# A convolution block on eight Trainium2 cores: one gate projection moved from behind the norm's sums to ahead of them

## The chip, the cores and the metric

The kernel runs on the eight NeuronCores of one Trainium2 chip, cores 0 to 3 on one die and 4 to 7 on the other. Each core computes 256 of the 2048 tokens, with all the weights, and no core waits for another. The metric is the device time of the slowest core, in microseconds.

## The reference, cut to what matters

```python
def conformer_conv_mixer(h, w_in, w_dw, b_dw, ln_g, ln_b, w_out):
    u = h @ w_in                              # 1024 -> 3 * 2048
    a, b, gate = jnp.split(u, 3, axis=-1)
    v = a * jax.nn.sigmoid(b)
    v = causal_dwconv(v, w_dw) + b_dw         # 31 taps
    v = layernorm(v, ln_g, ln_b)              # over 2048 channels
    return (jax.nn.silu(v) * jax.nn.silu(gate)) @ w_out

x = x + conformer_conv_mixer(rmsnorm(x, norm_g), ...)
return rmsnorm(x, final_g)
```

SEQ = 2048, D_MODEL = 1024, D_INNER = 2048, float32, one layer. What matters here: the layer norm needs the sums over all 2048 channels of the convolved v, the gates need nothing of it, and the output projection needs both.

## The kernel before, in words

**Tiling.** Channels lie on partitions, in 16 blocks of 128; tokens are the free dimension (256, and 30 more ahead for the convolution). The input projection has 48 chunks of 128 output channels: for each block a chunk of a and one of b (286 columns), and a gate chunk (256 columns). Each goes to one of four PSUM banks, chunk i to bank i mod 4. `ORDER` lists them: pairs of blocks with one gate after each pair, so chunks 0 to 39, and then the eight gates left, chunks 40 to 47 (blocks 8 to 15).

**Full and split chunks.** `HOW` has a letter for each chunk. "f" is full: TensorE multiplies the float32 weights directly (`project`, L967, two matmul records for each of 8 slices of the contraction). The others are split: weights and activations are each a high part plus a low part, and TensorE makes three products in a faster format for each slice (L977: high times high, high times low, low times high). ScalarE makes the high part (`make_hi`, L469). The low part is made on VectorE ("v", L610), on POOL ("p", L854), or by DMA ("d"): ScalarE writes the negated high part (L472), and POOL issues a DMA that adds the weights from memory to it (`add_lo`, L865). `PREP[i]` is the step at which a chunk's parts are made; high and low parts live in five slots used in turn.

**Queues.** Raw weights have ten slots. SP loads chunk i when chunk i - 10 has given its slot back: a full chunk when TensorE is done with it, a split one when its low part (or its negative) is made. SP's queue is in order: the loads of chunks 48 to 59 (the output weights), then the final gain and the input rows, then chunks 60 to 63.

**The convolution.** For each pair of blocks the 31 taps are shared: ScalarE makes products (L516), POOL adds them (L877) and folds the halves (L881), VectorE does its own taps (L687) and merges both (L639). `ACT_UNTIL` and `DVE_UNTIL` say, as written-out tables, how far each engine is with this work at each of the 48 steps of the projection.

**The norm's sums.** For the first seven pairs VectorE adds up the values and squares beforehand; TensorE sums these totals over the partitions (`add_totals`, L993 and L994) and adds the last pair (`add_sums`, L1000 and L1004). The place in TensorE's queue is set by `LATE`: it projects chunks 0 to `N_IN - LATE - 1`, makes the sums, and then projects the last `LATE` chunks. With `LATE` = 3 these are 45 (full), 46 and 47 (split, low part on POOL). ScalarE goes by the same constant: it drains gate `N_IN - LATE - 1`, makes the last square, and leaves the drains of the late gates between the steps of the norm.

**Behind the sums.** ScalarE squares the mean, VectorE forms the variance, POOL takes the power -0.5 (L897), ScalarE puts the result on a diagonal, and TensorE spreads it over the partitions (`spread_rstd`, L941). `RSTD_AT` = (1, 4) puts this into the second late chunk, ahead of its fifth slice. Then the normalized blocks are made in groups of one or two: mean off (L780), scale (L785) on VectorE, swish (L579) on ScalarE, times the gate (L792) on VectorE, high part y_hi (L586) on ScalarE, low part y_lo (L799) on VectorE. Between these ScalarE drains a late gate (L490) behind each of the first groups, and both engines make the parts of the output weights.

**The output projection** (L1029) runs over 16 chunks of the contraction, each with 12 products of 512 columns into the four banks; chunk k needs y_lo of block k, and the banks must have been drained of gates 44 to 47. The residual, the final norm and the stores follow.

The constants and lines that the change touches, as the profile numbers them: `HOW`, `LATE`, POOL's loop over `make_lo` ahead of L897.

```python
for i in range(N_IN - LATE):        # TensorE
    project(i)
    ...
add_totals()
for p in range(TOTAL_PAIRS, PAIRS):
    add_sums(p)
for i in range(N_IN - LATE, N_IN):
    project(i)
```

Of the kernel before, what the change touches and what calls it, by code (L numbers as in the profile page):

```python
# [43 lines left out]
LAST_ODD_TAP = (DVE_TAPS[0] - 2) // 2 * 2 + 1  # L44
HEAD_SPLITS = 4
FIRST_SPLITS = 6
HOW = "fffpfvvvvdvdvfffpddfdfpfdffddvfdddffddffdfffffpp"
PREP = (0, 0, 0, 0, 0, 0, 4, 4, 4, 4, 6, 6, 6, 7, 9, 9, 10, 10, 13, 14, 14, 14, 15, 19, 20, 21, 21, 22, 22, 25, 25, 25, 29, 30, 30, 34, 34, 34, 34, 37, 37, 37, 41, 41, 43, 39, 40, 41)
YIELD_AT = (4, 5, 8, 9, 11, 12, 14, 15, 16, 17, 19, 20, 22, 23, 24, 25, 27, 28, 29, 30, 31, 35)
ACT_UNTIL = (0, 0, 5, 12, 22, 24, 24, 24, 29, 31, 34, 41, 54, 57, 58, 58, 67, 69, 78, 83, 89, 90, 97, 106, 108, 113, 119, 120, 124, 130, 142, 142, 149, 150, 155, 163, 174, 181, 190, 194, 207, 208, 208, 208, 208, 208, 208, 208)  # L50
DVE_UNTIL = (0, 0, 9, 16, 16, 34, 34, 34, 35, 49, 55, 64, 74, 76, 92, 97, 104, 115, 115, 128, 150, 159, 159, 159, 175, 185, 185, 185, 198, 201, 221, 236, 245, 247, 251, 266, 269, 274, 288, 296, 309, 314, 321, 324, 326, 329, 333, 334)
RAW, SPLIT, PROD, PACC, SQ, UBANKS = 10, 5, 4, 6, 4, 4
LATE = 3
RSTD_AT = (1, 4)
OUT_HEAD = 2
POOL_LO = 1
# [30 lines left out]

FULL = [i < N_IN and HOW[i] == "f" for i in range(N_ALL)]

# [4 lines left out]
def nth_split(i):  # L94

    return i - sum(FULL[:i])
# [4 lines left out]
def lo_engine(i):  # L101

    if i < N_IN:
        return {"v": "dve", "p": "pool", "d": "dma"}[HOW[i]]
    return "pool" if i < N_IN + POOL_LO else "dve"


def nth_lo(i):

    return sum(lo_engine(j) == lo_engine(i) for j in SPLIT_CHUNKS if j < i)  # L110
# [82 lines left out]
def lo_due(step):  # L193

    return HEAD_DVE + sum(PREP[j] <= step and j >= FIRST_SPLITS and not FULL[j] and lo_engine(j) == "dve" for j in range(N_IN - LATE))


def prepared_at(step):

    return [j for j in range(FIRST_SPLITS, N_IN - LATE) if PREP[j] == step and not FULL[j]]  # L200

# [32 lines left out]
def conv_block_kernel(nc, xT, x_rows, ident_in, vec_in, w_dw, final_g, w_in, w_out, out):  # L234
# [4 lines left out]
    with ctx:  # L239
# [65 lines left out]
        def part(t, n, size):  # L305
            return t[:, n * size:(n + 1) * size]
# [90 lines left out]
        def adds_through(p, j, side):  # L397

            return ADD_AT[p, j, side] + 1
# [12 lines left out]
        def source(i):  # L412
            if i < N_IN:
                kind, blk = ORDER[i]
                return w_in[kind * BLOCKS + blk]
            return w_out[i - N_IN]
# [46 lines left out]
        def _(act):  # L463
            def make_hi(i):
                if FULL[i]:
                    return
                wait_loaded(act, i)
                free_split_slot(act, i)
                nc.scalar.activation(part(w_hi, nth_split(i) % SPLIT, D), part(w_raw, i % RAW, D), ACT.Copy)\  # L469
                  .then_inc(hi_set, 1)  # L470
                if lo_engine(i) == "dma":
                    nc.scalar.activation(part(w_lo, nth_split(i) % SPLIT, D), part(w_raw, i % RAW, D), ACT.Copy,  # L472
                                         scale=-1.0).then_inc(neg_set, 1)
# [19 lines left out]
            def products(lo, hi):  # L493

                for r in range(lo, hi):
                    p, j, s = COUPLES[r // 2]
                    side = r % 2
                    c, k = 2 * p + s, 2 * j + side
                    if k == 0:
                        act.wait_ge(v_ready, c + 1)  # L500
                        if c >= PACC:

                            act.wait_ge(conv_done, c - PACC + 1)
                    if j == 0:
                        dst = part(pacc, c % PACC, 2 * TOK)
                    else:
                        fill = FILL_AT[p, j, s]
                        if side == 0 and fill >= PROD:
                            act.wait_ge(pool_added, adds_through(*FILLS[fill - PROD]))
                        dst = part(prod, fill % PROD, 2 * TOK)  # L510
                    dst = dst[:, side * TOK:(side + 1) * TOK]
                    if k == 0:
                        nc.scalar.activation(dst, tap(c, k), ACT.Identity, scale=weight(c, k), bias=bdw[:, c:c + 1])\
                          .then_inc(prod_ready, 1)
                    else:
                        nc.scalar.activation(dst, tap(c, k), ACT.Copy, scale=weight(c, k)).then_inc(prod_ready, 1)  # L516

            def square(p):
                wait_centered(act, p)
                if p >= SQ:  # L520
                    act.wait_ge(total_s_set, 2 * (p - SQ + 1))
                nc.scalar.activation(part(sq, p % SQ, 2 * TOK), part(conv, p, 2 * TOK), ACT.Square).then_inc(squared, 1)
# [18 lines left out]
            act.wait_ge(wdw_in, 16)  # L541
            for i in range(N_IN - LATE):
                if i:
# [7 lines left out]
                for p in range(PAIRS):  # L551
                    if SQUARE_STEP[p] == i:
                        square(p)
            products(ACT_UNTIL[N_IN - LATE - 1], 2 * len(COUPLES))
            for i in range(N_IN - LATE, N_IN):
                make_hi(i)
            drain(N_IN - LATE - 1)
            for p in range(PAIRS):
# [280 lines left out]
        @block.gpsimd  # L839
        def _(pool):  # L840
            pool.wait_ge(vec_in_sem, 16)
            for k in range(KD):
                if k % KX == 0:
                    pool.wait_ge(x_in[k // KX], 16)
                nc.gpsimd.tensor_scalar(part(xg, k, T), part(x_sb, k, T), nrm[:, k:k + 1], 1.0,
                                        op0=ALU.mult, op1=ALU.mult).then_inc(x_gained, 1)
            pool.wait_ge(const_set, 1)
            pool.wait_ge(x_eps_set, 1)
            nc.gpsimd.tensor_tensor(x_r, x_eps, half4[0:XC, 0:X_COLS], ALU.pow).then_inc(x_rstd, 1)

            def make_lo(i):
                pool.wait_ge(hi_set, nth_split(i) + 1)
                slot = nth_split(i) % SPLIT
                nc.gpsimd.tensor_tensor(part(w_lo, slot, D), part(w_raw, i % RAW, D), part(w_hi, slot, D).bitcast(f32),  # L854
                                        ALU.subtract).then_inc(pool_lo_set, 1)

            def add_lo(i):
                if FULL[i] or lo_engine(i) == "dve":
                    return
                if lo_engine(i) == "pool":  # L860
                    make_lo(i)
                    return
                pool.wait_ge(neg_set, nth_lo(i) + 1)
                slot = nth_split(i) % SPLIT
                pool.dma_start(part(w_lo, slot, D), source(i), accum_op=ALU.add).then_inc(lo_added[slot], 16)  # L865

            def add_products(lo, hi):

                for n in range(lo, hi):
                    p, j, side = ADD_ORDER[n]  # L870
                    total = part(pacc, (2 * p + side) % PACC, 2 * TOK)
                    if j < ADDS[p]:
                        pool.wait_ge(prod_ready, 2 * COUPLE_AT[p, j, side] + 2)
                        if j > 1:
                            pool.wait_ge(pool_added, adds_through(p, j - 1, side))
                        fill = FILL_AT[p, j, side]
                        nc.gpsimd.tensor_tensor(total, total, part(prod, fill % PROD, 2 * TOK), ALU.add)\  # L877
                          .then_inc(pool_added, 1)
                    else:
                        pool.wait_ge(pool_added, adds_through(p, ADDS[p] - 1, side))  # L880
                        nc.gpsimd.tensor_tensor(total[:, 0:TOK], total[:, 0:TOK], total[:, TOK:2 * TOK], ALU.add)\  # L881
                          .then_inc(pool_added, 1)

            pool.wait_ge(x_diag, X_COLS)
            for i in range(FIRST_SPLITS):
                add_lo(i)
            for i in range(N_IN):
                for j in prepared_at(i):
                    add_lo(j)
                if i in YIELD_AT:  # L890
                    pool.wait_ge(lo_set, lo_due(i))
                add_products(adds_ready(ACT_UNTIL[i - 1]) if i else 0, adds_ready(ACT_UNTIL[i]))
            add_products(adds_ready(ACT_UNTIL[N_IN - 1]), len(ADD_ORDER))
            for i in range(N_IN - LATE + 1, N_IN):
                make_lo(i)
            pool.wait_ge(v_eps_set, 1)
            nc.gpsimd.tensor_tensor(v_r, v_eps, half4[:, 0:TILES], ALU.pow).then_inc(v_rstd, 1)  # L897
            for i in range(N_IN, N_IN + POOL_LO):
                make_lo(i)
            for t in range(TILES):  # L900
                pool.wait_ge(row_eps_set, t + 1)
                nc.gpsimd.tensor_tensor(row_r[:, t:t + 1], row_eps[:, t:t + 1], half4[:, 0:1], ALU.pow).then_inc(row_rstd, 1)  # L902
# [192 lines left out]
```

## Time and profile before

| | before |
|---|---|
| time, median of 3 runs | 253.52 us (253.35 to 253.53) |
| time of the profiled execution | 253.38 us |
| its span on the slowest core (core 2) | 251.6 us |
| busy: TensorE, VectorE, ScalarE, POOL | 240.7, 202.4, 181.8, 156.2 us |
| HBM read, written | 44.00 MB, 1.05 MB |

The span runs from the first to the last instruction of a core; the execution's own time is 1.8 us longer. In the rows below, PE is TensorE, PEld its weight loads, DVE VectorE, ACT ScalarE, POOL GpSimd, SP the engine that issues most DMAs. Times are in microseconds from the start of the span. A name such as w_lo stands for all buffers of that name. Matmuls overlap, so that a group's busy time is longer than the time that it adds; the chain of waits has what each adds. PEclk is the granted clock of TensorE, 1.00 being 2.4 GHz.

### The profile page before, as it was taken

The numbers are of one execution on the slowest core, as the hardware profiler recorded it, in microseconds if no ns is written. First come the engines' busy times: TensorE is split into PE (matmuls) and PEld (weight loads), VectorE is DVE, ScalarE is ACT, GpSimd is POOL, SyncE is SP. The second block draws the span as 40 slices with busy tenths as digits, with TensorE's granted clock in tenths as the row PEclk, the third lists the DMA queues.
The fourth block names the chain that finished last, engine by engine and source line by source line (L and its number), as shares of the span: only waits on it lengthen the run. The fifth ranks groups of instructions, "written<-read, shape, count | busy, mean of one in ns | idle before, by whom it ended". The sixth has DMA issues, their size and how long they took to land.

```text
span 251.6 us, 3854 instructions; the slowest of 8 cores (234.0 to 251.6 us)
## 1 busy us (share of the span) xinstructions
PE 240.7 (96%) x1240; PEld 211.3 (84%) x1240; DVE 202.4 (80%) x453; ACT 181.8 (72%) x355; POOL 156.2 (62%) x140
## 2 busy tenths in 40 slices
PE   7699999999999999999999999999999999999990
PEld 7388999999889998888989989888888978888770
DVE  0349999999598699698799997999915899987443
ACT  3329997698957989977699888998447685776221
POOL 1434969599979978959699988999956200000000
PEclk9999888888888888888888888888889999999997
DMA  6999979982299377978979699464432999500022
GB/s 133 303 318 343 307 206 285 244 237 46 83 181 307 100 173 162 217 202 177 262 144 219 201 156 270 98 154 162 126 126 83 256 243 314 191 0 0 3 83 83
DMA packets 13268, 45.30 MB, mean 180 GB/s; under 512 B 1600, under 2 KB 1856, under 8 KB 13248
## 3 DMA queue, kind: packets, MB, share of 16 engines
q1 hardware_dynamic: 11232, 37.71, 49.8%
q0 software_dynamic: 2016, 7.34, 17.2%
q8 instruction: 10, 0.16, 0.3%
q14 instruction: 10, 0.08, 0.1%
HBM read 44.00 MB, written 1.05 MB: 179 GB/s over the span
## 4 chain that ended last, share of the span: by engine, by line
PE 84%; issue 4%; DVE 3%; DMA 3%; ACT 3%; SPq 1%; DVEq 0%; POOLq 0%; POOL 0%; ACTq 0%
PE u L967 37%; PE u L977 34%; PE u L1029 12%; DMA x_sb<-xT_dram 3%; ACT w_hi L469 1%; DVE conv L792 1%; DVE y_lo L799 1%; PE col_ps L924 0%; ACT conv L579 0%; PE bc_ps L985 0%; DVE conv L785 0%; DVE x_sq L715 0%; PE bc_ps L933 0%; PE bc_ps L1000 0%; PE bc_ps L1004 0%
## 5 line engine op out<-in xcount | busy, mean ns | idle before, releaser
L877 POOL TENSOR_TENSOR pacc<-pacc,prod 128x512 f32<-128x512 f32 x88 | 112.6, 1396 | 13.7 <-ACT prod L516 9.4
L687 DVE SCALAR_TENSOR_TENSOR acc<-v,wdw,acc 128x256 f32<-128x256 f32 x240 | 97.0, 482 | 0.0
L967 PE MATMUL u<-h,w_raw 128*128 128x286 f32 (+1 forms) x320 | 88.9, 444 | 0.0
L967 PEld LDWEIGHTS u<-h,w_raw 128*128 128x128 f32 x320 | 69.1, 218 | 15.9
L516 ACT ACTIVATE prod<-v,wdw 128x256 f32<-128x256 f32 x176 | 74.9, 499 | 2.3 <-POOL pacc L877 2.2
L977 PE MATMUL u<-h_hi,w_hi 128*128 128x286 f32 (+1 forms) x208 | 67.7, 326 | 0.0
L977 PE MATMUL u<-h_hi,w_lo 128*128 128x286 f32 (+1 forms) x208 | 64.8, 312 | 0.0
L977 PE MATMUL u<-h_lo,w_hi 128*128 128x286 f32 (+1 forms) x208 | 64.8, 311 | 0.0
L469 ACT ACTIVATE w_hi<-w_raw 128x1024 fp32r<-128x1024 f32 x42 | 42.8, 1048 | 7.5 <-DMA w_raw<-w_in_dram 5.6
L977 PEld LDWEIGHTS u<-h_lo,w_hi 128*128 128x128 f32 x208 | 44.9, 216 | 0.7
L977 PEld LDWEIGHTS u<-h_hi,w_hi 128*128 128x128 f32 x208 | 44.9, 216 | 0.7
L977 PEld LDWEIGHTS u<-h_hi,w_lo 128*128 128x128 f32 x208 | 44.8, 215 | 0.0
L902 POOL TENSOR_TENSOR stat<-stat 128x1 f32<-128x1 f32 x2 | 1.1, 548 | 49.9 <-DVE stat L829 49.9
L610 DVE TENSOR_TENSOR w_lo<-w_raw,w_hi 128x1024 fp32r<-128x1024 f32 x22 | 27.0, 1254 | 2.3 <-ACT w_hi L469 1.9
L1029 PE MATMUL u<-w_hi,y_hi 128*128 128x512 f32 x64 | 25.1, 392 | 0.8 <-DVE y_lo L799 0.8
L1029 PE MATMUL u<-w_lo,y_hi 128*128 128x512 f32 x64 | 24.9, 389 | 0.0
L1029 PE MATMUL u<-w_hi,y_lo 128*128 128x512 f32 x64 | 24.9, 389 | 0.0
L854 POOL TENSOR_TENSOR w_lo<-w_raw,w_hi 128x1024 fp32r<-128x1024 f32 x6 | 14.5, 2425 | 8.0 <-ACT w_hi L469 8.0
L865 POOL DMA_DIRECT2D w_lo<-w_in_dram x14 | 12.8, 911 | 8.4 <-ACT w_lo L472 8.4
L619 DVE TENSOR_TENSOR v<-u,sig 128x286 f32<-128x286 f32 x15 | 6.8, 452 | 11.6 <-PE u L967 6.2
L490 ACT ACTIVATE gate<-u 128x256 f32<-128x256 f32 x16 | 6.0, 377 | 13.4 <-PE u L967 9.3
L1029 PEld LDWEIGHTS u<-w_hi,y_hi 128*128 128x128 f32 x64 | 12.0, 188 | 4.0 <-issue 1.6
(93 smaller groups left out, 240.4 us busy)
## 6 DMA issues: line engine op xcount, KB each, us to landing
w_raw<-w_in_dram SPq DMA_DIRECT2D x48, 512.0 KB, 7.9
w_raw<-w_out_dram SPq DMA_DIRECT2D x16, 512.0 KB, 5.3
w_lo<-w_in_dram POOLq DMA_DIRECT2D x14, 512.0 KB, 6.4
x_sb<-xT_dram SPq DMA_DIRECT2D x4, 288.0 KB, 7.2
rows<-x_rows_dram SPq DMA_DIRECT2D x2, 512.0 KB, 13.3
out_dram<-rows SPq DMA_DIRECT2D x4, 256.0 KB, 2.1
fin_g<-final_g_dram SPq DMA_DIRECT2D x1, 512.0 KB, 11.1
wdw<-w_dw_dram SPq DMA_DIRECT2D x1, 248.0 KB, 8.7
```

The lines of the kernel that those rows point to most:

```text
L469: nc.scalar.activation(part(w_hi, nth_split(i) % SPLIT, D), part(w_raw, i % RAW, D), ACT.Copy)\
L490: nc.scalar.activation(part(gate, blk, TOK), u[i % UBANKS][:, 0:TOK], ACT.Copy if blk < RAW_GATES else ACT.Silu).then_inc(gate_ready, 1)
L516: nc.scalar.activation(dst, tap(c, k), ACT.Copy, scale=weight(c, k)).then_inc(prod_ready, 1)
L610: nc.vector.tensor_tensor(part(w_lo, slot, D), part(w_raw, i % RAW, D), part(w_hi, slot, D).bitcast(f32), ALU.subtract).then_inc(lo_set, 1)
L619: nc.vector.tensor_tensor(part(v, blk, T)[:, FIRST:T], u[i % UBANKS][:, FIRST:T], part(sig, blk % 2, T)[:, FIRST:T], ALU.mult).then_inc(v_ ...
L687: nc.vector.scalar_tensor_tensor(out=a, in0=tap(c, k), scalar=weight(c, k), in1=a, op0=ALU.mult, op1=ALU.add)\
L854: nc.gpsimd.tensor_tensor(part(w_lo, slot, D), part(w_raw, i % RAW, D), part(w_hi, slot, D).bitcast(f32), ALU.subtract).then_inc(pool_lo_s ...
L865: pool.dma_start(part(w_lo, slot, D), source(i), accum_op=ALU.add).then_inc(lo_added[slot], 16)
L877: nc.gpsimd.tensor_tensor(total, total, part(prod, fill % PROD, 2 * TOK), ALU.add)\
L967: last = nc.tensor.matmul(to, w_raw[:, at:at + P], hk(h if i >= HEAD else xg, k, lo), start=k == 0, stop=k == KD - 1)
L977: last = nc.tensor.matmul(to, stationary(w, i, k), hk(hp, k, lo), start=k == 0 and n == 0, stop=k == KD - 1 and n == 2)
L1029: last = nc.tensor.matmul(u[2 * t + b][:, :], y_parts[y][:, t * P:(t + 1) * P], w[:, at:at + BANK], start=k == 0 and n == 0, stop=last_k a ...
```

## The change

`HOW` and `LATE` change, and POOL's loop skips full chunks.

```diff
-HOW = "fffpfvvvvdvdvfffpddfdfpfdffddvfdddffddffdfffffpp"
+HOW = "fffpfvvvvdvdvfffpddfdfpfdffddvfdddffddffdffffdfp"
-LATE = 3
+LATE = 2
...
             for i in range(N_IN - LATE + 1, N_IN):
-                make_lo(i)
+                if not FULL[i]:
+                    make_lo(i)
```

| chunk | before | after |
|---|---|---|
| 45 | full, behind the sums | split, low part by DMA, parts made at step 39, ahead of the sums |
| 46 | split (POOL), behind | full, behind the sums |
| 47 | split (POOL), behind | split (POOL), behind |

22 chunks are full and 26 split in both. The spreading of the reciprocal deviation falls into chunk 47 instead of 46. `PREP[45]` was 39 already and had no effect for a chunk that was full.

## Rows read from the trace of the kernel before

**Rows 1.** The page: busy time by engine, and the chain that ended last by engine

```profile
PE 240.7 (96%) x1240; PEld 211.3 (84%) x1240; DVE 202.4 (80%) x453; ACT 181.8 (72%) x355; POOL 156.2 (62%) x140
...
PE 84%; issue 4%; DVE 3%; DMA 3%; ACT 3%; SPq 1%; DVEq 0%; POOLq 0%; POOL 0%; ACTq 0%
```

**Rows 2.** Cores: span and mean granted clock

```profile
core 0: 239.7 us, clock 0.978
...
core 2: 251.6 us, clock 0.873
```

**Rows 3.** Core 2, the chain of waits in order of time: start, us, what

```profile
168.54 3.20 PE u L977 x24
171.74 16.34 PE u L967 x64
188.08 0.43 PE bc_ps L993 x2
...
190.67 3.45 PE u L967 x16
194.12 1.42 PE u L977 x12
195.54 0.46 PE col_ps L941 x4
...
201.16 0.37 ACT gate L490
...
205.88 0.14 issue
206.01 24.78 PE u L1029 x108
```

**Rows 4.** Core 2, TensorE's waits: in total, times, longest

```profile
PE u L1029 <- DVE y_lo L799: 0.8, 2, 0.5
```

**Rows 5.** Core 2, timeline: start, us, engine, line, operation; end of the convolution, last square

```profile
181.40 1.57 POOL L881 TENSOR_TENSOR pacc<-pacc 128x256 f32<-128x256 f32 x2
...
182.91 0.75 DVE L639 TENSOR_TENSOR conv<-acc,pacc 128x256 f32<-128x256 f32 x2
...
188.40 0.62 ACT L522 ACTIVATE sq<-conv 128x512 f32<-128x512 f32 x1
```

**Rows 6.** Core 2, windows: length, busy time by engine, PEclk, DMA share, GB/s

```profile
180.00:185.00 5.00, 5.00 (x21) 4.24 (x20) 3.55 (x10) 1.00 (x3) 2.98 (x4) 0.81 0.36 108
185.00:190.00 5.00, 5.00 (x24) 4.39 (x23) 0.00 (x0) 3.54 (x6) 4.21 (x2) 0.97 0.53 146
```

**Rows 7.** Core 2, timeline of VectorE: low parts of y, blocks 0 and 1

```profile
198.65 0.42 DVE L799 TENSOR_TENSOR y_lo<-conv,y_hi 128x256 fp32r<-128x256 f32 x1
...
201.65 0.42 DVE L799 TENSOR_TENSOR y_lo<-conv,y_hi 128x256 fp32r<-128x256 f32 x1
```

**Rows 8.** Core 2, timeline of ScalarE and POOL: gate 40's preparation, products of the last pair

```profile
158.82 1.04 ACT L472 ACTIVATE w_lo<-w_raw 128x1024 fp32r<-128x1024 f32 x1
...
165.83 2.50 ACT L516 ACTIVATE prod<-v,wdw 128x256 f32<-128x256 f32 x6
...
171.91 0.91 ACT L516 ACTIVATE prod<-v,wdw 128x256 f32<-128x256 f32 x2 [0.29 <-POOL pacc L877]
...
160.96 0.87 POOL L865 DMA_DIRECT2D w_lo<-w_in_dram  x1
```

**Rows 9.** Core 2, timeline of POOL behind the convolution

```profile
185.79 4.68 POOL L854 TENSOR_TENSOR w_lo<-w_raw,w_hi 128x1024 fp32r<-128x1024 f32 x2 [2.81 <-ACT w_hi L469]
```

**Rows 10.** Cores 0 (first three lines) and 1: TensorE after a wait, and windows as in rows 6

```profile
131.50 0.58 PE L977 MATMUL u<-h_hi,w_hi 128*128 128x286 f32 x1 [5.21 <-DMA w_lo<-w_in_dram]
...
130.00:135.00 5.00, 3.50 (x15) 3.53 (x16) 4.72 (x13) 4.32 (x8) 5.00 (x6) 0.51 0.50 107
135.00:140.00 5.00, 5.00 (x25) 4.66 (x25) 2.52 (x7) 0.00 (x0) 1.46 (x2) 0.81 0.91 181
...
127.49 0.37 PE L977 MATMUL u<-h_hi,w_hi 128*128 128x286 f32 x1 [1.77 <-DMA w_lo<-w_in_dram]
...
125.00:130.00 5.00, 3.23 (x25) 3.02 (x24) 5.00 (x14) 4.80 (x10) 5.00 (x6) 1.00 0.93 319
```

## The prediction

> **What bounds the kernel now.** I read the page's totals first: TensorE is busy for 96% of the span and stands for 84% of the chain that ended last [rows 1]. So the question is where TensorE doesn't set the pace. The view of the cores comes next: eight cores do the same work, and the slowest sets the time. Core 2 took 251.6 us at a mean clock of 0.873; core 0 ran near full clock and was 12 us shorter [rows 2]. The sum is therefore made on core 2.
>
> The chain of waits of core 2 shows the place of the change [rows 3]. Gates 41 to 44 run from 171.74 on (64 matmuls), the norm's sums (L993 to L1004) from 188.08 to 190.67, then the full gate 45 (3.45 us), half of the split gate 46 (1.42), and the spreading of the reciprocal deviation at 195.54. Until there the chain lies on TensorE. Then it leaves: from 196.0 to 206.01 it goes through VectorE and ScalarE (mean off, scale, swish, gate, split), while TensorE works through the rest of 46, through 47 and the first two output chunks beside it. At 206.01 it is back on TensorE, with 108 matmuls in a row.
>
> So two paths run from the end of the sums, S = 190.67, to the start of output chunk 2:
> - the norm's path takes 206.01 - 190.67 = 15.34 us;
> - TensorE's own work has 15.34 less what it waited. The view of waits gives 0.8 us in two waits for y_lo, the longest 0.5 [rows 4]; the other lies near the end. So 14.9 us or so.
>
> They are balanced to half a microsecond. Ahead of S it is different. The last merges of the convolution are done at 182.91 + 0.75 = 183.66, 4.4 us before TensorE comes to the sums, and POOL's last adds at 182.97; the last square (ACT, 188.40 to 189.02) is made behind the drain of gate 44 and is there 1.65 us before S, while the L1004 matmuls that read it are the sums' last [rows 5]. It follows the drain, and so slips with TensorE. TensorE waits for none of this. S is set by TensorE's own queue alone.
>
> **The change part by part.**
>
> *One gate moves from behind S to ahead of it.* Number and kinds of the projections stay: one full gate and one split gate are left behind the sums (46 and 47), and gate 45 becomes split and runs ahead. In [rows 3] half a split gate of 256 columns (12 L977 matmuls) takes 1.42 us at full clock; a whole one takes 2.84. Those of 41 to 44, at the granted clock of 0.81, take 16.34 / 4 = 4.09 each against 3.45 for a full one at 1.00. The split gate 40 took 3.20 at 0.81. The clock is 0.81 up to 185, and 0.97 is the mean of 185 to 190, that is, it rose at about 185.8 [rows 6]. The third gate would start at 188.08, so at full clock: 2.84, with 3.20 as the upper bound. All of it lies on the path: TensorE had no idle time ahead of the sums for it to fill. Term: S comes **2.84 us later**.
>
> *Behind S.* The reciprocal deviation is spread at the fourth slice of the second gate, after 3.45 + 1.42 us, as before. So the norm's path starts at the same distance from S. TensorE's own work up to output chunk 2 shrinks from 14.9 to about 12.1 us, but the path it meets there is the norm's, 15.34. What the moved gate had covered is now idle time: on the clock of before, TensorE would come to the first output product at 195.54 + 0.46 + 1.42 = 197.42, while y_lo of block 0 is ready at 198.65 + 0.42 = 199.07 and that of block 1 at 202.07 [rows 7]. With the 0.14 us of issue that the chain shows ahead of 206.01 that is a wait of about 1.8 us where there was none. An output chunk has 12 products, 24.78 / 108 x 12 = 2.75 us: 199.2 + 2.75 leaves 0.25 ahead of chunk 1, and 202.2 + 2.75 leaves 0.8 ahead of chunk 2 (at 206.01 - 0.27, below). The moved gate gives nothing back.
>
> *One drain fewer.* ScalarE emptied gate 47 at 201.16 (0.37) inside that path; now gate 47 is emptied one group earlier, where 46 was, and the later place is empty. The next weight copy started 0.37 later in the chain, 0.27 later by the engine's own starts, which overlap by 0.1; VectorE's low part waits for that copy, and so follows. Term: **-0.27**; bounds 0 and -0.37. The drain that takes the earlier place wants gate 47 done at about 197.4 on the clock of before and comes behind y_hi of block 0, at about 197.9, so it doesn't wait.
>
> *Preparation of gate 45 at step 39.* The nearest rows are gate 40's [rows 8]: ScalarE's high part and negative (1.04 us each, two activations of the same shape), and 0.87 us on POOL to issue the DMA. ScalarE gets both in the convolution's last stretch, behind the second of the six products that start at 165.83, so at about 166.7; in exchange it makes one high part less after the products, which cost nothing there. From 171.91 on it waited for POOL to give back a product buffer, 0.3 at each pair, so it led by all four buffers and most of the 2 us are absorbed by that lead. POOL can't absorb the issue: it is busy throughout there. The convolution ends 0.6 to 0.9 later (bounds: 0 and 2.9, if ScalarE's two microseconds came through too). Cover: 4.4 us before, 7.2 with the gate; term 0. The low part of gate 40, issued at 160.96, was used at 168.54, 7.6 us on, with no wait; that of 45 would have from about 171 to 188: hidden. The raw slot of 45 is freed by the negative instead of by TensorE, so SP issues load 55 earlier, and load 56 now waits for full gate 46. That is the same distance after S at which 55 was waited for, and the loads queued behind it on SP (57 to 59, then the final gain, the rows, 60 to 63) slip with S by at most 2.84, as the work that reads them does. Term 0.
>
> *POOL behind the convolution* makes one low part instead of two; both were done at 185.79 + 4.68 = 190.47 [rows 9], ahead of S, and its next work, the power, needs the sums. Term 0.
>
> *The clock.* It rose some 2 us after VectorE and POOL had fallen idle. If it follows them by that much, it comes up to 0.9 later: at most 0.9 x 0.19 = 0.17 us. I take 0.1, bounds 0 and 0.17.
>
> By the Trainium skill (TensorE: Matmul & The Clock Gate, the peak-current limiter in Part 1) a die goes to 13/16 of the clock once a third core runs dense matmuls and stays there while that load lasts. The trace agrees with the level, 0.81, but not with its end: at 186 TensorE is as dense as before and has the full clock. By the rule the moved gate would cost 3.20, by the rows 2.84; I take the rows.
>
> **The sum.** 253.38 (the profiled execution's own time; its span is 251.6, so 1.8 lie around it) + 2.84 - 0.27 + 0.1 = 256.05. That execution is 0.14 under the median of the three runs, 253.52, so 256.05 to 256.2; I say **256.1**, 1.0% slower. Bounds of the terms alone: 2.84 - 0.37 + 0 = +2.5 to 3.20 + 0 + 0.17 = +3.4, so 255.9 to 256.9.
>
> **The rivals.**
>
> *The low clock holds.* The limit falls only when the norm leaves gaps on TensorE, not when the convolution ends. Then the third gate costs 0.36 more, the sums 2.59 x 0.185 = 0.48, gate 46 0.64, half of 47 about 0.18 (4.09 against 3.45 is 18.5%): +1.66, so 257.7. Against it: on core 2 the clock was up at 186 with no gap on TensorE. 5%. (That the low clock lasts as long as the dense load is the rule of the Trainium skill cited above.)
>
> *The clock falls.* The new idle time behind S lets TensorE's clock drop to 1.2 GHz. Core 0 shows it: after a wait of 5.21 us for a DMA the clock was 0.51 in 130 to 135 and 0.81 in 135 to 140, so some 6.8 us at half clock; core 1 waited 1.77 us and kept 1.00 [rows 10]. My wait of 1.8 is nearly core 1's. If it fell, 6.8 us of output products would lose 3.4 us, of which the later waits absorb up to 1.1: 258.4 to 259.5. 4%.
>
> *No change.* TensorE's own work, not the norm's path, sets the time from S to output chunk 2. Then each gate is worth the same on either side of S and the time stays at 253.5. It would need a norm's path under 12.1 us where it takes 15.34. 4%.
>
> *Faster.* The sums wait for the convolution on the core that decides. Then the moved gate fills that wait. It decides from the point where the merges end 2.84 us after TensorE has come to the sums, 7.2 later than here. POOL's two low parts would then end past the moment at which the power is wanted, and leaving one out gives up to 4.68 / 2 = 2.34 besides the 0.27: 253.52 - 2.61 = 250.9. Against it: 4.4 us of slack on core 2, of which the preparation of 45 takes at most 2.9. 2%.
>
> **How the numbers follow.** Forecast 85%, the rivals 5, 4, 4 and 2. The range leaves out both clock rivals, no change and faster, 15% together: the terms' 255.9 to 256.9, widened by about 0.4 for chains that shift by a tenth or two in each of their dozen steps: 255.5 to 257.3. About 0.2% (0.5 us) is what a measurement of this kernel can tell from no change. Slower by more: 85 + 5 + 4 = 94%; within: 4%; faster: 2%.
>
> **What would show it.** In the changed profile: 24 L977 matmuls stand directly ahead of L993; S near 193.6; the distance from S to the spreading still 4.87; TensorE waits about 2.9 us for y_lo (L799) in place of 0.8, the longest about 1.8; output chunk 2 starts 15.0 to 15.2 after S; one gate drain stands between the y_hi splits; the convolution ends by 184.6; the granted clock is up by 186.7 and stays at 1.00 through the waits. I am wrong if TensorE waited ahead of the sums before, if it has no new waits behind them, if its clock in the output stage isn't 1.00, or if the distance from S to output chunk 2 shrinks by more than half a microsecond.

## The result, and the profile after

The changed kernel took 256.51 us, median of four runs (256.17 to 256.68), against 253.53 before: a ratio of 1.0099, with a 95% interval from 1.0061 to 1.0137 (the ratio on record, which isn't the plain quotient of the two medians, 1.0118). The forecast was 256.1, slower. Ratios and intervals are taken over the executions in which the two dies agree; one of the kernel before at 264.4 us, and a few of 262 to 266 us in the later comparisons, are in a slower state and left out of them. The profiled execution took 256.17 us; its spans go from 253.7 to 254.4 us, the slowest on core 4. A second comparison gave 257.22 against 254.05: 1.0136 [1.0104, 1.0168].

Lines of `project` and what follows are one higher in the changed kernel (L968 for L967, L978 for L977, L994 to L1005 for the sums, L1030 for the output products). First the chain of waits of core 4 (start, us, what), to be held against [rows 3]:

```profile
172.31 16.21 PE u L968 x64
188.53 2.84 PE u L978 x24
191.36 0.43 PE bc_ps L994 x2
...
193.95 3.45 PE u L968 x16
197.41 1.42 PE u L978 x12
198.83 0.46 PE col_ps L942 x4
...
201.19 0.37 ACT gate L490
...
204.45 1.05 ACT w_hi L469
...
208.90 0.14 issue
209.03 24.78 PE u L1030 x108
```

The 24 products of gate 45 stand ahead of the sums and take 2.84 us. From the end of the sums to the spreading it is 4.88 us, as before. From there to output chunk 2 the chain lies on VectorE and ScalarE; behind y_hi of block 1 the next weight copy comes at once (204.45), where before there was gate 47's drain. From the end of the sums to chunk 2 it is 15.08 us, before 15.34.

Core 2, the slowest before, can be read against itself. Its chain after, in a view that ends at 212 us and so shows only the first 15 output products of the row:

```profile
193.39 3.45 PE u L968 x16
...
208.47 3.68 PE u L1030 x15
```

The sums end at 193.39 against 190.67, so 2.72 later; chunk 2 starts at 208.47 against 206.01, 2.46 later; the span is 254.0 against 251.6, 2.4 longer. All that core 2 lost is there at chunk 2.

TensorE's waits on core 4 (total, times, longest), against [rows 4]:

```profile
PE u L1030 <- issue: 1.8, 1, 1.8
...
PE u L1030 <- DVE y_lo L799: 1.0, 2, 0.6
```

The line with "issue" is the wait ahead of output chunk 0, 1.78 us, for which the profile names no releaser. VectorE's timeline has y_lo of block 0 done at 201.94 + 0.42 = 202.36, and TensorE's has the first output product 0.10 later. It is the new gap.

```profile
201.94 0.42 DVE L799 TENSOR_TENSOR y_lo<-conv,y_hi 128x256 fp32r<-128x256 f32 x1
...
202.46 0.47 PE L1030 MATMUL u<-w_hi,y_hi 128*128 128x512 f32 x1 [1.78 <-issue]
```

The end of the convolution on core 5, from VectorE's timeline, first before and then after:

```profile
182.75 0.75 DVE L639 TENSOR_TENSOR conv<-acc,pacc 128x256 f32<-128x256 f32 x2
```

```profile
183.01 0.42 DVE L639 TENSOR_TENSOR conv<-acc,pacc 128x256 f32<-128x256 f32 x1 [0.25 <-POOL pacc L881]
183.69 0.42 DVE L639 TENSOR_TENSOR conv<-acc,pacc 128x256 f32<-128x256 f32 x1 [0.26 <-POOL pacc L881]
```

The last merge ends at 184.11 instead of 183.50 and now waits for POOL, which had the DMA to issue. It is 0.6 us later and hidden: TensorE comes to the sums at 190.52.

One thing is not as forecast. The windows of core 0 in the changed kernel (length, busy times, PEclk, DMA share, GB/s):

```profile
201.00:202.00 1.00, 0.29 (x1) 0.30 (x2) 0.83 (x3) 1.00 (x2) 0.00 (x0) 1.00 1.05 107
202.00:203.00 1.00, 1.00 (x4) 0.78 (x3) 1.00 (x2) 0.72 (x2) 0.00 (x0) 0.57 1.13 201
203.00:204.00 1.00, 1.00 (x3) 0.74 (x3) 1.00 (x4) 0.63 (x2) 0.00 (x0) 0.50 0.79 225
204.00:205.00 1.00, 1.00 (x4) 0.77 (x3) 0.83 (x3) 1.00 (x2) 0.00 (x0) 0.50 1.02 283
205.00:206.00 1.00, 1.00 (x5) 0.81 (x4) 1.00 (x2) 0.72 (x2) 0.00 (x0) 0.73 0.93 258
```

Behind the new gap TensorE ran at 1.2 GHz for 3.4 us, on cores 0 and 3; the other six kept 2.4 GHz with the same gap. On these two chunk 2 came 15.65 us behind the sums, not 15.08.

### The profile page after: what moved, and what is told of

It is laid out like the page before. It is cut to its first block, busy times and chain, and to the rows that moved or that the text cites. A ratio compares the mean times of both kernels' runs of the same rounds, so it can differ in the third digit from the quotient of the medians.

```text
span 254.4 us, 3855 instructions; the slowest of 8 cores (253.7 to 254.4 us)
## 1 busy us (share of the span) xinstructions
PE 241.8 (95%) x1240; PEld 211.7 (83%) x1240; DVE 202.6 (80%) x453; ACT 182.6 (72%) x356; POOL 155.2 (61%) x140
## 4 chain that ended last, share of the span: by engine, by line
PE 72%; DMA 9%; ACT 8%; issue 4%; DVE 3%; SPq 2%; DVEq 0%; POOLq 0%; POOL 0%; ACTq 0%
PE u L968 31%; PE u L978 28%; PE u L1030 11%; DMA w_lo<-w_in_dram 5%; DMA w_raw<-w_in_dram 4%; ACT w_hi L469 4%; ACT prod L516 2%; DVE conv L792 1%; ACT h_hi L538 1%; SPq L440 1%; SPq L436 1%; DVE y_lo L799 1%; ACT conv L579 0%; PE bc_ps L986 0%; DVE conv L785 0%
## 5 line engine op out<-in xcount | busy, mean ns | idle before, releaser
L968 PE MATMUL u<-h,w_raw 128*128 128x286 f32 (+1 forms) x320 | 89.0, 444 | 0.0
L968 PEld LDWEIGHTS u<-h,w_raw 128*128 128x128 f32 x320 | 69.0, 218 | 15.9
L978 PE MATMUL u<-h_hi,w_hi 128*128 128x286 f32 (+1 forms) x208 | 68.2, 328 | 0.2 <-DMA w_lo<-w_in_dram 0.2
L978 PE MATMUL u<-h_hi,w_lo 128*128 128x286 f32 (+1 forms) x208 | 64.9, 312 | 0.0
L978 PE MATMUL u<-h_lo,w_hi 128*128 128x286 f32 (+1 forms) x208 | 64.9, 312 | 0.0
L978 PEld LDWEIGHTS u<-h_hi,w_hi 128*128 128x128 f32 x208 | 45.0, 216 | 1.1 <-issue 0.4
L978 PEld LDWEIGHTS u<-h_lo,w_hi 128*128 128x128 f32 x208 | 45.0, 216 | 0.7
L978 PEld LDWEIGHTS u<-h_hi,w_lo 128*128 128x128 f32 x208 | 44.9, 216 | 0.0
L1030 PE MATMUL u<-w_hi,y_hi 128*128 128x512 f32 x64 | 25.2, 394 | 2.9 <-issue 1.8
L1030 PE MATMUL u<-w_lo,y_hi 128*128 128x512 f32 x64 | 24.9, 389 | 0.0
L1030 PE MATMUL u<-w_hi,y_lo 128*128 128x512 f32 x64 | 24.9, 389 | 0.0
L854 POOL TENSOR_TENSOR w_lo<-w_raw,w_hi 128x1024 fp32r<-128x1024 f32 x5 | 12.2, 2437 | 11.4 <-ACT w_hi L469 11.4
L865 POOL DMA_DIRECT2D w_lo<-w_in_dram x15 | 13.8, 920 | 8.4 <-ACT w_lo L472 8.4
L1030 PEld LDWEIGHTS u<-w_hi,y_hi 128*128 128x128 f32 x64 | 12.0, 188 | 6.6 <-issue 4.2
```

Of the source, the lines that this page charges most:

```text
L968: last = nc.tensor.matmul(to, w_raw[:, at:at + P], hk(h if i >= HEAD else xg, k, lo), start=k == 0, stop=k == KD - 1)
L978: last = nc.tensor.matmul(to, stationary(w, i, k), hk(hp, k, lo), start=k == 0 and n == 0, stop=k == KD - 1 and n == 2)
L1030: last = nc.tensor.matmul(u[2 * t + b][:, :], y_parts[y][:, t * P:(t + 1) * P], w[:, at:at + BANK], start=k == 0 and n == 0, stop=last_k a ...
```

## The experiments

Kernels compared together ran on one chip, beside the kernel before: e1 to e4, then e5 to e8, then r1 to r4. By the record e1 to e4 and r1 to r4 ran on one chip and e5 to e8 on another; for the first comparison, of before and after, the chip isn't on record. Each comparison has its own time of before.

One number carries most of what follows: **D**, from the end of the sums to the start of output chunk 2. To have it for all cores it is taken from TensorE's timeline (from the end of the last matmul of the sums to the start of the 25th output product), and so is the start of the spreading, which is up to 0.17 us less there than in the chain. What lies behind chunk 2 took 45.2 to 45.6 us in the kernels of the table, on every core.

| kernel | gates behind the sums | spreading | D | cores with 0.50 behind the gap |
|---|---|---|---|---|
| before | 3 | 4.72 | 15.35 | none |
| after | 2 | 4.72 | 15.08 on six, 15.65 on two | 0, 3 |
| e1 | 3 | 4.84 | 15.47 | none |
| e2 | 2 | 4.82 | 15.18 on core 7, 15.52 to 15.77 on seven | all but 7 |
| e3 | 2 | 4.29 | 15.03 | none |
| e4 | 4 | 4.59 | 18.39 | none |
| r1 (after again) | 2 | 4.72 | 15.08 on five, 15.67 on three | 0, 5, 6 |
| r2 (e5 again) | 2 | 4.72 | 15.07 | none |
| r3 (e7 again) | 2 | 4.29 | 14.76 | none |
| r4 (e8 again) | 3 | 4.29 | 15.30 | none |

**e1: the preparation without the move.** Against the changed kernel:

```diff
-LATE = 2
+LATE = 3
+PREPARED = 46
-RSTD_AT = (1, 4)
+RSTD_AT = (1, 5)
-    return [j for j in range(FIRST_SPLITS, N_IN - LATE) if PREP[j] == step and not FULL[j]]
+    return [j for j in range(FIRST_SPLITS, PREPARED) if PREP[j] == step and not FULL[j]]
...
-            for i in range(N_IN - LATE, N_IN):
+            for i in range(PREPARED, N_IN):
                 make_hi(i)
```

> Gate 45 is split and prepared at step 39 with its low part by DMA, as in the change, but three gates stay behind the sums (45 split, 46 full, 47 split); the spreading sits ahead of slice 5 of gate 46, 2.84 + 2.16 = 5.00 us behind the sums against 4.87 before. Theory (position is what costs): the time of before plus at most 0.13, so 253.4 to 253.8; the sums end where they did (core 2: about 190.7); the convolution's last merges end 0.6 to 0.9 later than 183.66, with over 3 us left ahead of the sums. Rival (the preparation on ScalarE, POOL and the DMA is what costs): 256 or more, with TensorE waiting ahead of the sums or for w_lo.

253.95 us (253.64 to 254.98) against 253.91 (253.47 to 254.54) for the kernel before: the preparation costs nothing that can be seen. No ratio or interval is on record for e1 and e2. The merges, on core 4, and the chain:

```profile
184.96 0.42 DVE L640 TENSOR_TENSOR conv<-acc,pacc 128x256 f32<-128x256 f32 x1 [0.26 <-POOL pacc L882]
```

```profile
188.46 0.43 PE bc_ps L995 x2
...
191.04 2.86 PE u L979 x24
193.90 2.16 PE u L969 x10
196.06 0.46 PE col_ps L943 x4
```

The convolution ends 3.1 us ahead of the sums, 1.9 later than in the trace of before on this core (1.2 of that is a later start of everything from gate 40 on), and nobody waits for it. The spreading comes 0.12 us later than before, where 0.13 was expected, and D is 0.12 longer: behind the sums the norm's path passes this delay on in full.

**e2: the move without the preparation.** `HOW` as before, so that a full gate, 45, goes ahead of the sums and both split ones stay behind.

```diff
-HOW = "fffpfvvvvdvdvfffpddfdfpfdffddvfdddffddffdffffdfp"
+HOW = "fffpfvvvvdvdvfffpddfdfpfdffddvfdddffddffdfffffpp"
-RSTD_AT = (1, 4)
+RSTD_AT = (1, 6)
-            for i in range(N_IN - LATE + 1, N_IN):
+            for i in range(N_IN - LATE, N_IN):
```

> The letters of before (45 full, 46 and 47 split on POOL), with two gates behind the sums instead of three and no DMA for gate 45; the spreading sits ahead of slice 6 of gate 47, 2.84 + 2.13 = 4.97 us behind the sums. Theory (position costs what the moved gate takes): a full gate at the full clock is 3.45, so 253.5 + 3.45 - 0.27 + 0.10 = 256.8 (256.4 to 257.3), TensorE waits for y_lo about 1.4 us or more ahead of output chunk 0. Rival (preparation costs): 253.3 to 253.7.

257.32 (257.03 to 258.29) against 253.91: 3.4 us more, where the theory had 3.3 (256.8 against 253.5). Five full gates run ahead of the sums, and the position alone costs what the gate takes. The view of TensorE's waits on core 0:

```profile
PE u L1030 <- issue: 2.5, 1, 2.5
```

A gap of 2.5 us ahead of chunk 0, and seven of eight cores had the half clock behind it. Core 7, with no half clock, has D = 15.18: the 15.08 of the changed kernel and the 0.10 by which the spreading was later.

**e3: the spreading earlier.** In the changed kernel, `RSTD_AT = (1, 2)`.

> The changed kernel with the spreading ahead of slice 2 of gate 47 (4.16 us behind the sums by TensorE's queue, 4.87 before), where the diagonal is there 4.2 to 4.3 us behind the sums. Theory (behind the sums the norm's path is the bound, not TensorE): the whole advance of about 0.5 us comes through, 256.5 - 0.5 = 256.0, TensorE waits some 0.1 for the diagonal and S to output chunk 2 is 14.5 to 14.6. Rival (TensorE's own queue or the weights bound it): no change, 256.5.

256.54 us, 1.0098 [1.0078, 1.0118] against before: nothing gained, and D fell by 0.05 where 0.5 was expected. My expectation fell, for a reason that ScalarE's timeline on core 2 shows; the changed kernel first, e3 second:

```profile
200.63 0.37 ACT L490 ACTIVATE gate<-u 128x256 f32<-128x256 f32 x1
```

```profile
201.10 0.38 ACT L490 ACTIVATE gate<-u 128x256 f32<-128x256 f32 x1 [0.17 <-PE u L978]
```

The sums of core 2 ended at 193.39 and 193.92, so the two drains began 7.24 and 7.18 us behind them. y_hi of block 0 had come earlier, but the drain behind it waits for gate 47, and ScalarE is in order. TensorE had lost time itself: at the second slice it waited for the diagonal (the spreading took 0.71 in the chain, not 0.46), and gate 47 ended 7.15 us behind the sums instead of 6.76. The norm's path ran through TensorE. e7 tests this.

**e4: four gates behind the sums.** The letters of before, with

```diff
-LATE = 3
+LATE = 4
-RSTD_AT = (1, 4)
+RSTD_AT = (1, 3)
```

> The letters of before with four gates behind the sums (44 and 45 full, 46 and 47 split); the spreading sits ahead of slice 3 of gate 45, 3.45 + 1.30 = 4.75 us behind the sums. Theory (gates behind the sums help only until TensorE's own work is as long as the norm's path): the sums end some 3.5 us earlier, TensorE has no wait for y_lo ahead of chunks 0 to 2, and only the 0.44 us that it waited before are gained: 253.0 to 253.3. Rival A (every gate behind the sums is worth its own time): 250. Rival B (the convolution's end, 183.66 against an arrival at 183.98, or the drain of gate 47, holds TensorE up): 253.5 to 255, with a wait ahead of the sums or for a bank.

253.20 us, 0.9977 [0.9959, 0.9995]: a little faster than both kernels. From TensorE's chain of core 4:

```profile
185.05 0.43 PE bc_ps L994 x2
...
187.64 4.75 PE u L968 x22
192.39 0.44 PE col_ps L942 x4
...
200.65 11.44 PE u L1030 x50
```

The sums end some 3 us earlier than before, D is 3.04 longer, and the chain goes through with no wait. Chunk 2 starts at 205.79 on the mean of cores 2 to 7, against 205.88 in the trace of before; but that trace is of another comparison, and there gate 40 began 0.9 us sooner. The fair partner is e1, with the same projections in the same comparison: on its cores 0 to 5 gate 40 began at 168.93 on the mean, in e4 at 168.94, and chunk 2 at 206.32. That is 0.53 later than in e4, and 0.12 of it is e1's later spreading. So the fourth gate is worth about 0.4 us in the traces, the wait that was left for it to fill, and 0.1 to 1.0 by the interval, not its own time. This is the mirror of the change: with a third gate behind the sums TensorE's own work nearly fills D. Rival A would have had 250.

**e5: TensorE kept busy in the gap**, by matmuls ahead of the output projection's loop.

```diff
+KEEP_BUSY = 7
+            for n in range(KEEP_BUSY):
+                nc.tensor.matmul(acc[0][:, TOK:TOK + P], ones_e[:, :], ones_e[:, :], start=True, stop=True)
```

> The changed kernel with seven matmuls of 128 columns on constants put into the gap ahead of output chunk 0 (some 0.22 us each, 1.5 us of the 1.8), written to a bank that nothing reads. Theory (the time over the chain's sum, 256.5 against 256.1, is the half clock that TensorE gets on some cores after the new gap): no core shows 0.50 between 190 and 240 us, output chunk 2 starts 15.1 us behind the sums on all of them (15.65 on cores 0 and 3 of the changed kernel), and the time is 256.0 to 256.3. Rival (the excess comes from the head of the kernel or is scatter): 256.5, whatever the clock.

**e6: one gate behind the sums.**

```diff
-LATE = 2
+LATE = 1
-RSTD_AT = (1, 4)
+RSTD_AT = (0, 4)
-            drain(N_IN - LATE)
...
-                if g < LATE - 1:
-                    drain(N_IN - LATE + 1 + g)
+                if g < LATE:
+                    drain(N_IN - LATE + g)
```

(POOL's loop starts one chunk earlier, as in e2.)

> One gate alone behind the sums (47, split); 46 goes ahead of them too. The spreading sits ahead of slice 4 of gate 47 and waits for the diagonal, some 4.35 us behind the sums against 4.87. Theory (each further gate ahead of the sums costs its whole time): + 3.45 - 0.5 against the changed kernel where the clock stays up, so 259.4; TensorE has two gaps, of 2.8 us ahead of the spreading and 1.8 to 2.3 ahead of output chunk 0, and if a gap brings the half clock, most cores now show 0.50 there and add 0.3 to 1.5: 259.4 to 261. Rival (the first gate cost what it did by its preparation or by its kind, and the position is free): 256.5.

**e7: e3 with gate 47's drain one group later.**

```diff
-                if g < LATE - 1:
-                    drain(N_IN - LATE + 1 + g)
+                if 1 <= g < LATE:
+                    drain(N_IN - LATE + g)
```

> The changed kernel with the spreading ahead of slice 2 of gate 47, as in e3, and the drain of gate 47 one group later, behind y_hi of block 1, so that ScalarE doesn't wait for TensorE's end of gate 47. Theory (e3 gained nothing since ScalarE's drain waited for gate 47: the norm's path then ran through TensorE): now the advance of 0.35 to 0.5 us comes through, output chunk 2 starts 14.5 to 14.7 us behind the sums, 256.0 to 256.2. Rival (something else holds chunk 2, such as the low parts of the output weights on VectorE): 15.0 and 256.5 again.

**e8: the kernel before with `RSTD_AT = (1, 2)`.**

> The kernel before (three gates behind the sums) with the spreading ahead of slice 2 of gate 46, where the diagonal is there 4.3 us behind the sums. Theory (before the change the norm's path and TensorE's own work were balanced to 0.44 us): the path shrinks by 0.5, TensorE no longer waits for y_lo ahead of chunk 2 and its own work, 14.9, is the bound; 0.3 to 0.45 us less than before, as much as four gates behind the sums gave. Rival (the norm's path has other slack or another resource binds): no change.

These four ran where the kernel before took 257.57 us. They gave 258.42 (e5, 1.0036 [1.0019, 1.0052]), 262.93 (e6, 1.0208 [1.0187, 1.0229]), 258.22 (e7, 1.0025 [1.0009, 1.0041]) and 257.57 (e8, 1.0000 [0.9988, 1.0012]). None of the absolute times that I had written down holds. Windows of core 4 in e8 show what differs:

```profile
195.00:200.00 5.00, 4.96 (x39) 4.66 (x38) 4.33 (x10) 2.94 (x8) 3.18 (x2) 1.00 0.49 140
200.00:205.00 5.00, 5.00 (x31) 4.57 (x30) 4.11 (x8) 4.36 (x8) 0.00 (x0) 0.87 1.02 261
205.00:210.00 5.00, 5.00 (x21) 4.18 (x20) 4.89 (x8) 3.62 (x6) 0.00 (x0) 0.81 0.97 353
```

The granted clock went back to 0.81 behind the sums, on all cores in e5, e6 and e8 and on four of eight (4 to 7) in e7. The Trainium skill (TensorE: Matmul & The Clock Gate, the peak-current limiter in Part 1) has that level last as long as the dense load. The traces agree with the level and not with that: on core 4 of e8 the clock was 1.00 in 195 to 200, 0.81 in 205 to 220 and 0.99 in 220 to 225, with TensorE busy for 4.96 to 5.00 us of every five. With TensorE slower behind the sums its own work is the longer path there: in e8 D is 15.9 to 16.7, with no wait ahead of chunk 2. That bears on the size of the change. The kernel before has no trace from this comparison, but took the time of e8. e5, two gates behind the sums, has D = 15.1 to 15.3, on each core 0.7 to 1.5 us less than e8, so that much of what its later sums cost comes back. It was 0.36% slower than before, where the changed kernel was 0.99% and 1.36% slower in its two comparisons. The changed kernel itself wasn't run beside e5 here, so how much of the difference comes from the 0.81 and how much from e5's matmuls stays open.

e7 has D = 14.7 to 14.8 on all cores, just above the 14.5 to 14.7 expected and not the 15.0 of the rival; its time of 258.22 beside e5's 258.42 tells little.

e6 goes the way of the theory that each gate ahead of the sums costs its time, but is not a clean measure of it: 4.5 us over e5, against 3.45 for the gate, 262.9 where 259.4 to 261 was expected, with the 0.81 and the half clock both in the difference. It does rule out the rival that the position is free. Its gaps brought the half clock on six of eight cores. Core 0 is the worst, with a gap of 2.86 us ahead of the spreading:

```profile
201.22 1.22 PE L941 MATMUL col_ps<-diag,ones 128*128 128x128 f32 x4 [2.86 <-ACT diag L572]
```

```profile
200.00:205.00 5.00, 3.78 (x16) 3.49 (x16) 3.83 (x9) 2.20 (x5) 2.70 (x2) 0.53 0.10 26
205.00:210.00 5.00, 4.38 (x11) 3.47 (x11) 3.96 (x8) 4.31 (x8) 0.00 (x0) 0.50 1.03 259
```

Ten microseconds at half clock took D to 16.55; core 7 of the same kernel had the same gap, 2.87, was never at half clock behind it and has 14.76.

**r1 to r4: after, e5, e7 and e8 once more, together**, and this time with a clock of 1.00 behind the sums, as for e1 to e4, on the same chip as those.

> The changed kernel itself, on the chip that the next three share. Theory: slower than before by the moved gate less the drain, 1.0% (2.6 us) where the chip has the full clock behind the sums, as on the first chip. Where it has the 0.81 there too, as on the chip of e5 to e8, TensorE's own work behind the sums is longer than the norm's path already in the kernel before, so that the moved gate costs less: 0.5 to 0.8%. Rival (the cost doesn't depend on the balance behind the sums): 1.0% on any chip.

257.22 against 254.05, 1.0136 [1.0104, 1.0168]: 2.6 to 4.3 us more. The forecast of 2.6 is at the low end; in the first comparison, 1.5 to 3.5 us, it was in the middle.

> e5 again, beside the changed kernel on one chip. Theory: 0.1 to 0.5 us less than the changed kernel, since no core gets the half clock in the gap ahead of output chunk 0. Rival (the half clock there is absorbed by the waits ahead of chunks 1 and 2): the same as the changed kernel.

256.63, 1.0121 [1.0084, 1.0158]. Windows of core 0 in r1 and r2, at 200 to 205 us:

```profile
200.00:205.00 5.00, 3.65 (x9) 2.90 (x10) 4.66 (x9) 4.35 (x9) 0.00 (x0) 0.67 1.05 257
```

```profile
200.00:205.00 5.00, 4.73 (x29) 3.76 (x27) 4.66 (x10) 4.36 (x9) 0.00 (x0) 1.00 1.00 256
```

With the seven matmuls in the gap all eight cores keep 1.00 and have D = 15.07; without, three have 15.67. So on a core that gets it the half clock costs 0.6 us. In the times the difference is the 0.6 of the medians, but the two intervals overlap: shown per core, not in the time.

> e7 again, beside the changed kernel on one chip. Theory: output chunk 2 starts 14.5 to 14.7 us behind the sums where the clock is 1.00 there, and the time is 0.3 to 0.5 us less than that of the changed kernel. Rival: the same as the changed kernel.

255.77, 1.0103 [1.0067, 1.0139]. D is 14.76 on every core, 0.32 less than in the changed kernel, where e3 had gained 0.05. ScalarE on core 2:

```profile
199.99 0.42 ACT L586 ACTIVATE y_hi<-conv 128x256 fp32r<-128x256 f32 x1
200.31 1.04 ACT L469 ACTIVATE w_hi<-w_raw 128x1024 fp32r<-128x1024 f32 x1
...
203.32 0.37 ACT L490 ACTIVATE gate<-u 128x256 f32<-128x256 f32 x1
```

No drain stands behind the first y_hi any more, and most of the advance of 0.43 comes through; 14.76 is just above the 14.5 to 14.7 expected, and not the rival's 15.0. The reading of e3 holds, in D; in the times the medians are 1.45 us apart, more than D can explain, and the intervals overlap.

> e8 again. Theory: where the clock behind the sums is 1.00, 0.3 to 0.45 us less than before (0.15%), with no wait for y_lo ahead of output chunk 2; where it is 0.81 there, no change, since TensorE's own work is the bound behind the sums already. Rival: no change on either kind of chip.

253.93, 0.9992 [0.9969, 1.0016]: no gain that can be seen, in the case for which I expected 0.3 to 0.45. TensorE's chain on core 2:

```profile
195.04 0.04 issue
195.08 0.71 PE col_ps L941 x4
195.79 4.98 PE u L977 x42
200.77 9.42 PE u L1029 x41
```

There is indeed no wait ahead of chunk 2 any more; TensorE's own work is the bound. But it had grown: TensorE came to the second slice at 4.16 us behind the sums (190.79) and had to wait for the diagonal, so that the spreading was done at 5.00 instead of 4.16 + 0.46. These 0.38 us pushed all behind it, and D went from 15.35 to 15.30. What one path gained the other lost.

## Why the prediction was right, and where it was not

**The bound.** The cost was put behind the sums, in a norm's path of 15.34 us against 14.9 of TensorE's work. e1 and e2 separate this from the preparation: e1 has all of that and no change of time, e2 none of it and 3.4 us more. The 14.9 shows where TensorE's work is the bound: 18.39 - 3.45 = 14.94 in e4, and 15.30 - 0.38 = 14.92 in r4.

**The moved gate, 2.84.** The chain has 2.84 for the 24 products; the sums of core 2 ended 2.72 later, since everything ahead of them ran 0.12 earlier.

**One drain fewer, -0.27.** D went from 15.35 to 15.08: -0.27.

**Preparation of 45, zero.** Right (e1). By the timelines of cores 4 and 5 the convolution ended 15.5 us behind the start of gate 40 in the kernel before and in e2, and 16.2 in the changed kernel and in e1, which alone have the preparation: it costs the convolution 0.7, within the 0.6 to 0.9, and TensorE nothing. The end was 0.6 later on core 5; on core 4 it ended at 184.91, past the 184.6 that I had named, because that core was 0.8 behind in everything from gate 40 on.

**The clock's rise, +0.1.** The reason was wrong. I had let it follow the convolution's end. On core 4 the mean clock of 185 to 190 is 0.98 in the changed kernel, though its convolution ended 1.5 later than before, and in e1 it is 0.88 in 180 to 185, so it rose while VectorE and POOL were still at work:

```profile
180.00:185.00 5.00, 5.00 (x22) 4.31 (x21) 4.35 (x12) 1.07 (x3) 4.93 (x5) 0.88 0.38 128
```

The length of the stretch tells more. In the traces of both kernels, e1 to e4 and r1 to r4 the clock stood at 0.81 for 159.6 to 162.4 us on every core that had it, whether that began at 21.5 or at 26.0 us and whether the convolution ended at 183.0 or at 187.2. So the rise came at a nearly fixed distance from the fall, and followed neither the convolution nor the sums. In e5 to e8, on the other chip, it did not keep to that length (118.6 to 174.0 us for the stretch ahead of the sums). What ends it no run here shows.

**The waits.** 1.78 ahead of chunk 0 (forecast 1.8), 0.06 ahead of chunk 1 (forecast 0.25) and 0.56 ahead of chunk 2 (forecast 0.8), on core 4.

**The clock stays at 1.00.** This is the step that failed. I priced a fall at 3.4 us, from a stretch of 6.8 us at half clock, gave it 4%, and judged from core 1's wait of 1.77 us that mine of 1.8 would be harmless [rows 10]. It fell on two of eight cores, and on three in r1. Both the chance and the price were off: the low stretch is 3.4 us long, which costs 1.7 us of TensorE's work, and the waits ahead of chunks 1 and 2 absorb 1.1 of that, so 0.6 is left. That is of the size of the 0.4 by which 256.51 lies above 256.1; but in the profiled execution the slowest core was 4, with a full clock and a head of the kernel that was slower, so the 0.4 is not shown to be the half clock's. That the forecast held although this step failed is in part luck: at the price that I had put on it, a fall would have given 258.4 or more.

The rivals "no change" and "faster" are ruled out by D and by the 6.4 us between the convolution's end on core 5 and the sums. "The low clock holds" didn't happen in the result; something like it did around e5 to e8.

## What to carry to other kernels

Work that doesn't depend on a reduction is worth its time behind the reduction only up to the length of the path that the reduction opens: measure both lengths from the point where they part, and put as much behind it as fills that length. Here two gates left a gap of 1.8 us, three fit to 0.4, and a fourth was worth about that 0.4, not its own 3.45. Moving the one dependent step earlier on either path can be lost again where an in-order engine meets a wait on the other path, as e3 and r4 showed.

## What the runs showed of the hardware

- A gap of 1.78 us on TensorE was followed by 3.4 us at 1.2 GHz on two or three cores of eight, and by none on the others, with the same instructions at nearly the same time. A gap of 2.5 us (e2) did so on seven of eight, and one of 0.8 to 1.1 us (e3, e7, r3) on none of twenty-four. That an idle TensorE falls to that level is in the Trainium skill (TensorE: Matmul & The Clock Gate, Part 1); the traces agree with the level, 0.50, and add that the same gap can go either way.
- With seven matmuls on constants in the gap none of the sixteen cores of e5 and r2 had the half clock there; the level 0.81 came all the same in e5.
- The kernel before took 253.5 to 254.1 us in three comparisons, two of them on one chip, and 257.6 in a fourth on another chip, whose kernels show 0.81 for part of the time behind the sums too.
- With all eight cores at the same work, in every trace outside that fourth comparison, the cores that had the 0.81 had it for 159.6 to 162.4 us and then 1.00 through matmuls that were as dense. In some traces a few cores never had it (cores 0 and 1 of the kernel before: 239.7 and 234.0 us instead of 251.6).
